# The mixer of the first block as one stream: units of two heads and half of the queries, turning by quarters, token values by transposes

**Profile.** One profiled execution on the slowest core, in us unless ns is written; L12 is line 12 of the kernel. 1 busy time (PEld: TensorE's weight loads), 2 busy tenths in 40 slices (PEclk: granted clock), 3 DMA queues, 4 the chain that ended last, 5 costly groups with the idle time before them and its releaser, 6 DMA issues.

```text
span 4073.0 us, 65470 instructions
## 1 busy us (share of the span) xinstructions
PE 3830.6 (94%) x25779; PEld 3206.1 (79%) x25779; DVE 2171.0 (53%) x3512; ACT 1420.7 (35%) x1998; POOL 1488.4 (37%) x503
## 2 busy tenths in 40 slices
PE   6999989999999996899999998999999899989998
PEld 5888867888888885788886665877778888878887
DVE  6444776444644386657544544777765634433232
ACT  3322343322432234231234443243425433335332
POOL 1433332444434332144332002144447744333442
PEclk9999989999999998899999999899999999999998
DMA  5454423454444341444321000334444432212221
GB/s 180 152 155 135 145 62 117 147 160 131 148 142 147 112 126 43 124 142 146 124 75 28 14 23 23 104 124 124 134 124 142 158 104 68 80 53 83 87 91 60
DMA packets 560079, 441.64 MB, mean 108 GB/s; under 512 B 60396, under 2 KB 558077, under 8 KB 559613
## 3 DMA queue, kind: packets, MB, share of 16 engines
q1 hardware_dynamic: 559869, 438.67, 34.9%
HBM read 431.58 MB, written 2.83 MB: 107 GB/s over the span
## 4 chain that ended last, share of the span: by engine, by line
PE 67%; DVE 14%; issue 11%; ACT 3%; POOL 2%; DMA 2%; SPq 1%; DVEq 0%; ACTq 0%; POOLq 0%
PE ps_all L2292 19%; PE ps_all L2294 19%; PE ps_all L2293 18%; DVE acc L2998 4%; DMA g_raw<-in_w_mod_dram 1%; PE ps_all L1988 1%; PE ps_all L2277 1%; POOL w_lo L874 1%; PE ps_all L2008 1%; ACT w_hi L1422 1%; PE ps_all L2272 1%; PE ps_all L2248 1%; PE ps_all L2273 1%; PE ps_all L2042 1%; PE ps_all L1865 1%
## 5 line engine op out<-in xcount | busy, mean ns | idle before, releaser
L879 POOL TENSOR_TENSOR w_lo<-raw,w_hi 128x2048 fp32r<-128x2048 f32 (+4 forms) x284 | 1198.2, 4220 | 2240.4 <-ACT w_hi L1422 2136.4
L2292 PE MATMUL ps_all<-h_hi,w_hi 128*128 128x512 f32 (+1 forms) x2704 | 1064.7, 394 | 23.2 <-ACT gate_t L1545 11.0
L2293 PE MATMUL ps_all<-h_lo,w_hi 128*128 128x512 f32 (+1 forms) x2704 | 1048.9, 388 | 0.0
L2294 PE MATMUL ps_all<-h_hi,w_lo 128*128 128x512 f32 (+1 forms) x2704 | 1048.9, 388 | 0.0
L1422 ACT ACTIVATE w_hi<-raw 128x2048 fp32r<-128x2048 f32 (+4 forms) x278 | 472.7, 1701 | 1414.3 <-PE ps_all L2294 1293.6
L2292 PEld LDWEIGHTS ps_all<-h_hi,w_hi 128*128 128x128 f32 x2704 | 516.3, 191 | 131.1 <-issue 12.8
L2998 DVE SCALAR_TENSOR_TENSOR acc<-g_raw,c_col,acc 128x256 f32<-128x256 f32 x1104 | 614.7, 624 | 1.7
L2294 PEld LDWEIGHTS ps_all<-h_hi,w_lo 128*128 128x128 f32 x2704 | 515.4, 191 | 104.5
L2293 PEld LDWEIGHTS ps_all<-h_lo,w_hi 128*128 128x128 f32 x2704 | 516.6, 191 | 100.6 <-issue 1.0
L2292 PE MATMUL ps_all<-hid_hi,w_hi 128*128 128x512 f32 (+1 forms) x1282 | 482.5, 376 | 21.2 <-DVE hid_lo L3113 13.8
L2294 PE MATMUL ps_all<-hid_hi,w_lo 128*128 128x512 f32 (+1 forms) x1282 | 475.3, 371 | 0.0
(11 more groups left out here) (414 smaller groups left out, 5370.1 us busy)
## 6 DMA issues: line engine op xcount, KB each, us to landing
raw<-in_w_ffn_gu_dram SPq DMA_DIRECT2D x88, 1024.0 KB, 5.0
g_raw<-in_w_mod_dram SPq DMA_DIRECT2D x72, 1024.0 KB, 4.9
raw<-in_ffn_w_in_dram SPq DMA_DIRECT2D x66, 1024.0 KB, 5.0
g_raw<-in_ada_w_dram SPq DMA_DIRECT2D x48, 1024.0 KB, 5.3
raw<-in_w_ffn_down_dram SPq DMA_DIRECT2D x32, 768.0 KB, 4.8
raw<-in_w_ffn_down_dram SPq DMA_DIRECT2D x32, 640.0 KB, 4.3
raw<-in_ffn_w_out_dram SPq DMA_DIRECT2D x24, 768.0 KB, 4.8
raw<-in_ffn_w_out_dram SPq DMA_DIRECT2D x24, 640.0 KB, 4.5
```

The lines of the kernel that those rows point to most:

```text
L879: nc.gpsimd.tensor_tensor(v(w_lo), v(raw), v(w_hi).bitcast(F32), ALU.subtract).then_inc(sem["w_split_lo"], 1)
L2292: nc.tensor.matmul(o, whi, mhi, start=first, stop=False)
L2293: nc.tensor.matmul(o, whi, mlo, start=False, stop=False)
L2294: return nc.tensor.matmul(o, wlo, mhi, start=False, stop=last)
```

**Starting point.**

| what | value |
|---|---|
| median of three runs | 4064.99 us (4061.95 to 4073.56) |
| profiled execution: its own time | 4074.79 us |
| profiled execution: its span | 4073.0 us |
| TensorE (PE) busy | 3830.6 us, 94% of the span |
| VectorE (DVE) busy | 2171.0 us, 53% |
| ScalarE (ACT) busy | 1420.7 us, 35% |
| GpSimd (POOL) busy | 1488.4 us, 37% |
| mean granted clock of TensorE | 0.968 of full speed |

**Task.**

```python
DEPTH = 2; D_MODEL = 1024; SEQ = 512; HEAD_DIM = 64; N_Q_HEADS = 8; N_KV_HEADS = 2
WINDOW = 128; BLOCK = 128; LRU_WIDTH = CONV_WIDTH = 256

def hybrid_mixer(h, w_in, w_out, sinks, ...):
    proj = h @ w_in                                   # 1024 x 2048
    q, k, v, lx, lg, sb, sc, sx = jnp.split(proj, offs, axis=-1)
    y_attn = sliding_window_attention(q, k, v, sinks) # blocks of 128 queries, 256 keys, ALiBi, sinks
    lx = causal_depthwise_conv(lx, lru_conv_w, lru_conv_b)
    y_lru = jax.nn.gelu(lg) * rg_lru(lx, ...)         # two sigmoid gates, sqrt, linear scan over tokens
    y_sc = sb * causal_depthwise_conv(sc * sx, sc_conv_w)
    y = jnp.concatenate([y_attn, y_lru, y_sc], axis=-1)
    return y @ w_out
```

**Modification.** The projection is split: the panels of the recurrence's input, of keys and values and of the first query pair are projected first, and the other five (the second query pair, the short convolution's three and the gelu's) become ten half-panel fills inside the attention. A unit of attention is now two heads (one of each key group) and two of the four query blocks, again eight units in all. The turning matmul is issued as four quarters of 64 x 64. The values are projected like the other features and then transposed, four 128 x 128 transposes, where before each token tile was projected on its own. Diagonals are made by one instruction instead of four, the maximum comes out negated, the recurrence's second half, the short convolution and four of the matrix-vector products move in between the units, and the output projection takes its rows in another order.

```diff
+MIX_PANELS = ("lx", "kv", "q0", "q1", "sc", "sx", "sb", "lg")
+MIX_FILLS = ((0,), (1,), (2, 3), (4,), (5, 6), (7,), (8,), (9,))
+MIX_SUMS = (1, 3, 4, 5, 6)
+MIX_ORDER = (6, 7, 0, 1, 2, 4, 5, 3)
...
-    diags = sb("diags", [P, 2, 4, P], at=tmp + 8192)
+    diags = sb("diags", [P, 2, 4, P], at=g_raw_at + 8192)
+    vt = sb("vt", [P, S], at=g_raw_at + 12288)
+    ysc = (sb("ysc_hi", [P, 2, S], F32R, at=hid + 24576), sb("ysc_lo", [P, 2, S], F32R, at=hid + 20480))
...
+                for n, k in enumerate(MIX_ORDER):
+                    pool.wait_ge(sem["h_hi"], b["h_hi"] + n + 1)
+                    hi, lo = mix_rows(k)
+                    nc.gpsimd.tensor_tensor(lo, mixed(k), hi.bitcast(F32), ALU.subtract).then_inc(sem["h_ready"], 1)
+                split_lo(ahead(st, 0, 7, True))
...
+        def fill_out(f):
+            j, c = 3 + f // 2, f % 2
+            if c:
+                act.wait_ge(sem["panel_used"], st["p0"] + j + 1)
+            else:
+                act.wait_ge(sem["mix_fill"], b["mix_fill"] + f // 2 + 1)
+            nc.scalar.activation(dest[MIX_PANELS[j]][:, c, :], ps_all[:, 2 + f % 2, :], ACT.Copy).then_inc(sem["in_evac"], 1)
+            if c and j < 7:
+                split_hi(ahead(st, 0, j, True))
...
+        act.wait_ge(sem["v_turned"], b["v_turned"] + 1)
+        nc.scalar.activation(mv[:, :, :].rearrange("p a b -> p (a b)"), ps_s[:, :], ACT.Copy).then_inc(sem["v_in"], 1)
+        evac(2)
         act.wait_ge(sem["lru_t"], b["lru_t"] + 1)
-        evac(5)
         for c in range(2):
             ins = nc.scalar.activation(ga[:, c, :], ga[:, c, :], ACT.Exp, scale=lsp[:, 4 + c:5 + c])
...
+        ins.then_inc(sem["lru_a"], 1)
+        for u in range(NQ):
+            exps(u)
+            if u >= 3 and u % 2:
+                keep(u // 2 - 1)
+            if u == NQ - 1:
+                high(0)
+                high(1)
+            for f in MIX_FILLS[u]:
+                fill_out(f)
+            if u == 0:
+                gate(1, gx, "gate_x_b", "gates_i")
+                act.wait_ge(sem["lru_m"], b["lru_m"] + 1)
+                nc.scalar.activation(lt[:, :, :], lt[:, :, :], ACT.Sqrt, scale=2.0).then_inc(sem["lru_s"], 1)
+            first_copy(u)
+        for n in range(2, 5):
+            high(n)
+        act.wait_ge(sem["in_evac"], b["in_evac"] + 13)
         nc.scalar.activation(lg[:, :, :], lg[:, :, :], ACT.Gelu_apprx_tanh).then_inc(sem["gelu"], 1)
...
+        keep(3)
+        high(5)
+        high(6)
+        high(7)
+        split_hi(ahead(st, 0, 7, True))
...
+        def fill(f):
+            j, c = 3 + f // 2, f % 2
+            if f >= 2:
+
+                pe.wait_ge(sem["in_evac"], b["in_evac"] + f + 2)
+            rows_of(ps_all[:, 2 + f % 2, :], j, c).then_inc(sem["panel_used" if c else "mix_fill"], 1)
...
+                    t = 2 * s + j
+                    for kh in range(2):
+                        for qh in range(2):
+                            ins = nc.tensor.matmul(ps_all[rows_at(kh), 4 + qh, t * HD:(t + 1) * HD], att[rows_at(qh), q, s, j * P + kh * HD:j * P + (kh + 1) * HD],
+                                                   diags[rows_at(qh), q, s, rows_at(qh)], start=True, stop=True)
+                            if (t, kh) == (7, 1):
+                                ins.then_inc(sem[f"at_t{qh}"], 1)
...
+        weights(0)
+        first_panel(st, [ps_g[:, c, :] for c in range(2)]).then_inc(sem["panel_used"], 1)
+        rows_of(ps_u[:, 0, :], 1, 0)
+        rows_of(ps_u[:, 1, :], 1, 1).then_inc(sem["panel_used"], 1)
+        pe.wait_ge(sem["in_evac"], b["in_evac"] + 1)
+        rows_of(ps_g[:, 0, :], 2, 0)
+        gates(0)
+        reduce_gemv(gemvs[0])
+
+        pe.wait_ge(sem["in_evac"], b["in_evac"] + 2)
+        for t in range(4):
+            ins = nc.tensor.transpose(ps_s[:, t * P:(t + 1) * P], vt[:, t * P:(t + 1) * P], ident[:, :])
+        ins.then_inc(sem["v_turned"], 1)
+        rows_of(ps_g[:, 1, :], 2, 1).then_inc(sem["panel_used"], 1)
         scores(0)
-        for h in range(NQ):
-            if h + 1 < NQ:
-                scores(h + 1)
-            if h >= 1:
-                values(h - 1)
-            weigh(h)
-            if h == 2:
-                for n in range(5, len(st["gemvs"])):
-                    reduce_gemv(st["gemvs"][n])
+        for u in range(NQ):
+            for f in MIX_FILLS[u]:
+                fill(f)
+            if u == 0:
+                gates(1)
+
+                pe.wait_ge(sem["gates_i"], b["gates_i"] + 2)
+            if u in MIX_SUMS[:len(gemvs) - 1]:
+                reduce_gemv(gemvs[MIX_SUMS.index(u) + 1])
+            if u + 1 < NQ:
+                scores(u + 1)
+            turn(u)
+            if u:
+                values(u - 1)
         values(NQ - 1)
...
+            V.tensor_tensor(diags[:, q, :, :], ident.rearrange("p (o q) -> p o q", o=1).broadcast_to([P, 4, P]),
+                            su.rearrange("p (n o) -> p n o", o=1).broadcast_to([P, 4, P]), ALU.mult).then_inc(sem["at_p"], 1)
...
+        for u in range(NQ):
+            share(u)
+            if u == 0:
+                mix_gemv(1)
+            elif u == 1:
+                dve.wait_ge(sem["gates_i"], b["gates_i"] + 2)
+                ch.link(V.tensor_tensor(gx[:, :, :], gx[:, :, :], cx[:, :, :], ALU.mult))
+                dve.wait_ge(sem["lru_s"], b["lru_s"] + 1)
+                dve.wait_ge(sem["lru_a"], b["lru_a"] + 1)
+                ch.link(V.memset(lt[:, :, 0:1], 1.0))
+                ch.link(V.tensor_tensor(gx[:, :, :], gx[:, :, :], lt[:, :, :], ALU.mult))
+                for c in range(2):
+                    ch.link(V.tensor_tensor_scan(lx[:, c, :], ga[:, c, :], gx[:, c, :], 0.0, ALU.mult, ALU.add))
+            elif u in (2, 3, 4):
+                mix_gemv(u)
+            elif u == 5:
+                dve.wait_ge(sem["in_evac"], b["in_evac"] + 9)
+                ch.link(V.tensor_tensor(sct[:, :, :], sct[:, :, :], sxt[:, :, :], ALU.mult))
+                for c in range(2):
+                    ch.link(V.tensor_scalar(sxt[:, c, :], sct[:, c, :], cw("sconv_w", 2, c, 3), None, ALU.mult))
+                    for t in (1, 2):
+                        o = sxt[:, c, t:]
+                        ch.link(V.scalar_tensor_tensor(o, sct[:, c, 0:S - t], cw("sconv_w", 2 - t, c, 3), o, ALU.mult, ALU.add))
+            elif u == 6:
+                dve.wait_ge(sem["in_evac"], b["in_evac"] + 11)
+                V.tensor_tensor(sxt[:, :, :], sxt[:, :, :], sbt[:, :, :], ALU.mult).then_inc(sem["y_sc"], 1)
+            if u + 1 < NQ:
+                soften(u + 1)
+            copy(u)
+            if u == 5:
                 for n in range(5, len(st["gemvs"])):
                     mix_gemv(n)
-        copy(NQ - 1)
+        dve.wait_ge(sem["gelu"], b["gelu"] + 1)
+        V.tensor_tensor(lt[:, :, :], lx[:, :, :], lg[:, :, :], ALU.mult).then_inc(sem["y_lru"], 1)
...
```

More of the change, by code:

```diff
@@ L406, in plan_block1 @@
     return steps
+MIX_PANELS = ("lx", "kv", "q0", "q1", "sc", "sx", "sb", "lg")
+MIX_FILLS = ((0,), (1,), (2, 3), (4,), (5, 6), (7,), (8,), (9,))
+MIX_SUMS = (1, 3, 4, 5, 6)
+MIX_ORDER = (6, 7, 0, 1, 2, 4, 5, 3)
 def mixer_step(a, l, gemvs):
     wp = weight_panels(a["w_in"][l])
[L411 removed]
+    starts = {"lx": 768, "kv": 512, "sc": 1536, "sx": 1792, "sb": 1280, "lg": 1024}
     def dma(i, j):
[L414 to L415 removed]
+        name = MIX_PANELS[j]
+        if name in starts:
+            return [(None, wp[:, :, starts[name]:starts[name] + 2 * P])]
         out = []
@@ L419, in dma @@
             for g in range(2):
-                head = g * 4 + 2 * (j - 6) + c
+                head = g * 4 + 2 * int(name[1]) + c
                 out.append((("cols", (2 * c + g) * HD, HD), wp[:, :, head * HD:head * HD + HD]))
@@ L552, in build @@
     sinks = small[:, 0:NQ]
+    nsinks = small[:, NQ:2 * NQ]
     lsp = small[:, 16:16 + 4 * 2]
@@ L621, in build, with mixed, mix_rows @@
     sem = {n: nc.alloc_semaphore(n) for n in names}
+    def mixed(k):
+        return mq[:, k, :] if k < 4 else lt[:, k - 4, :] if k < 6 else sxt[:, k - 6, :]
+    def mix_rows(k, s=slice(0, S)):
+        if k >= 6:
+            return [t[:, k - 6, s] for t in ysc]
+        return [t[:, k * S:(k + 1) * S][:, s] for t in (h_hi, h_lo)]
     def src(st):
@@ L897, in _ @@
             elif st["kind"] == "mixer":
-                for j in range(6):
+                for j in range(7):
                     split_lo(ahead(st, 0, j, True))
[L900 to L904, removed]
+                for n, k in enumerate(MIX_ORDER):
[3 more added lines that the diff above has]
+                split_lo(ahead(st, 0, 7, True))
             elif st["kind"] == "gather":
@@ new lines, in gate, with exps @@
+        def gate(m, to, bias, done):
+            for c in range(2):
+                act.wait_ge(sem["gates_mm"], b["gates_mm"] + m + 1)
+                nc.scalar.activation(to[:, c, :], ps_d[:, c, :], ACT.Sigmoid, bias=bc(bias, c)).then_inc(sem[done], 1)
+        def exps(h):
```

(161 more changed lines are left out.)

93 lines of the change are left out of this document (12 added, 81 removed).

**After the run.** The edit hardly moved the run time (-0.15%).

| | before | after |
|---|---|---|
| median, 20 runs each | 4068.2 us (4061.7 to 4073.6) | 4062.1 us (4057.5 to 4067.1) |
| profiled execution's span | 4073.0 us | 4058.1 us |

The three runs of before that stand further up are among its 20. The ratio is 0.9985, 95% interval 0.9978 to 0.9992. The change takes some 6 us away where 50 us were forecast.

What follows compares the result with a forecast made beforehand. TensorE was taken to bound the kernel, at 94% of the span. A layer's 126 us of work plus 13 us of waits, against 164 us, left about 25 us gained per layer, 50 in all: 4015 us, between 3985 and 4043.

Steps and rivals of the forecast that it cites:

- the prediction's prices for turning and values: Mixer: about 0.8 us less turning in each of eight units, and about 5 us less projection for values by whole rows.
- three panels, ten half-panel fills and eight units: One layer's TensorE work without waits: 33 us, 55 us and 38 us, together 126 us, against 164 us now.
- 4.7: Attention in the mixer: scores, turning and values at about 4.7 us a unit, 38 us a layer.
- Turning by quarters: Attention: another stage turns 8 tiles in 1.16 us by quarters, so about 0.8 us less for each of eight units.
- the 5 us reckoned: Projection: values by whole rows should save about 5 us, by the price of a panel.
- I allow 13 us a layer: Allowance for TensorE's waits on top of the 126 us of work, leaving about 25 us gained in each layer.
- the reciprocal, the gates and the matrix-vector products: Expected waits: 6.6 us reciprocal on VectorE and two gates before the first unit, a matrix-vector product before four units' bias.
- 164 us now: The time of one layer before the change, set against the estimated 126 us without waits.
- The way to the other side: VectorE and ScalarE stretch units to some 19 us, a layer takes 185 us instead of 164: about 4107 us; slower 0.08.
- Panels and fills: Projection work: eight panels took 93 us, so a half-panel is about 5.5 us and ten fills are 55 us.

**Why the prediction was right in its direction and wrong in its size.**

The forecast was 4015 us between 3985 and 4043; 4062.1 us was measured, 6 us less than before instead of 50. The direction came out, but not for the reason given. The change laid five of the eight panels of the projection, as half-panel fills, into TensorE's waits between units of attention (a unit is two heads and half of the queries). Those waits did not shrink: in the first layer's mixer TensorE stood 32.2 us where it had stood 25.0, in the second 40.1 us where it had stood 32.3. What made the mixers 12.5 and 12.9 us shorter was that TensorE was busy for 19.7 and 20.7 us less, nearly twice the 11 us or so that the prediction's prices for turning and values come to. That a saving reckoned too small covered waits reckoned too small was luck.

**The main cause.** GpSimd's subtractions (the low parts of weights and activations) hold VectorE up. Before, most of that fell beside a projection that kept TensorE busy; the change put VectorE's chain between TensorE's pieces, so that TensorE stops with it. With these subtractions cut to a few columns in the mixers, the kernel before took 4047.1 us and the kernel after 4000.2 us: then the change is worth 47 us. With them whole it is worth 6. VectorE lost about the same time to GpSimd in both kernels, 27 and 24 us of busy time in the first layer's mixer, but the mixer's length paid 6.2 us for it before and 27.5 us after (15.8 and 27.1 us in the second layer). Of those 27.5 us, 20 are waits of TensorE that went away, and 7.4 us are busy time at a granted clock of 0.96 instead of 0.91. What stays mixed in this: the cut also makes each panel's low part ready some 4 us sooner, which TensorE waited for directly by 2.4 us in that mixer. It also frees the panel's buffer sooner; but where TensorE waited longest behind a panel, 9.9 us, the panel's buffer had been free since 512.0 us of the span when its load was issued at 548.75, so that was not what the load waited for.

**The work held as a sum, not term by term.** The prediction summed three panels, ten half-panel fills and eight units to 126 us a layer if TensorE never waited. With the subtractions cut, the panels' loads put ahead and the output projection's first load issued earlier, the first layer's mixer took 130.3 us, with 8.5 us of waits left, so 122. But a unit took some 3 us at a granted clock of 1.00 and not 4.7, as scores and values became cheaper too, and the gates' matmuls, the sums of the matrix-vector products and the transposes, 3.9, 2.5 and 0.6 us, were not counted. Turning by quarters took 0.9 to 1.2 us a unit where nothing had stopped it, as in the stage from which the prediction took it. Projecting the values token tile by token tile had taken 10.7 us in the first layer, from 524.12 to 534.79 of the span; by whole rows it is half a panel, 5.5 us, and four transposes, 0.6 us: the 5 us reckoned.

**The step that failed: "I allow 13 us a layer" for waits.** The first layer's mixer took 162.7 us, so the waits and the lower clock were worth some 37 us over the 126. The trace shows over 30 us of waits: 4.3 us for the convolution ahead of the gates, 6.9 us for the second gate, 15.5 us for the diagonals by which VectorE normalises a unit's probabilities. The prediction named the reciprocal, the gates and the matrix-vector products, but priced VectorE's work by the means of the groups and did not ask which of it runs beside GpSimd. A product of two elements a partition took 4.4 us there and a product of 1024 columns 4.9 us, against 0.16 and 1.22 us undisturbed. The mean of 0.8 us that the groups view of before has for seven two-element steps hid one such case, of 4.6 us, among six of 0.17 us.

A second slip made the miss look smaller. The 126 us count the first panel in full, but the "164 us now" beside them are a window from 466 us of the span, inside that panel, which ended at 468.2. From the norm ahead of it, at 455.4, the mixer took 175.2 us. On that footing the prediction's own terms, 126 and 13 us, stand for 36 us a layer and not 25, and it is partly chance that the kernels with the subtractions cut differ by 47 us, near the 50 forecast.

The Trainium skill, "SBUF — State Buffer", section "Who interferes with whom", says that a VectorE instruction with two SBUF inputs contends with a GpSimd instruction that reads SBUF, over ports that are an exclusive lock. The trace agrees: the product's 4.44 us ended with GpSimd's 4.56, which had begun 0.14 us earlier.

**What the prediction did not see: the order of loads.** The sync queue issues weight panels and matrix-vector weights in turn, and a matrix-vector load waits for the product before it. As these products moved between the units, panels came late: ScalarE stood 11.6 us for one in the first layer and 13.5 us in the second, and TensorE 9.9 and 11.4 us behind it. With the panels' loads put ahead of the matrix-vector loads, 4048.8 us were measured, 13 to 16 us less.

**What the prediction left out: the output projection.** It took back 8.2 and 5.6 us. Its sums wait for matrix-vector products whose load waits for the last rows of its input, and these now end later, behind the gelu and behind GpSimd: in the first layer the load was issued 8.7 us after the mixer's end, where it had been 2.7. To load earlier alone gained nothing (4064.7 us), since the product's six steps then took 14.1 us beside GpSimd; with GpSimd's work cut there as well they took 2.5 us, and the output projections were 11.5 and 13.9 us shorter than with the loads moved alone. Beside the whole cut the earlier load does pay: moving both loads then gained 29 us, 14.2 of them in the output projections.

**The way to the other side** that the prediction named, VectorE and ScalarE stretching the units by copies, splits and products queued between them, came true in part: TensorE did stand behind them, but the mixers became 12.5 and 12.9 us shorter and not 21 us longer. Putting VectorE's extra work of a unit behind the next unit's bias made the kernel 7 to 9 us slower (4071.1 us), as it delays the products and with them the panels: ScalarE's longest wait for one grew from 11.6 to 15.6 us.

**The clock.** Panels and fills were priced by a projection that ran at a granted clock of 1.00. The two mixers ran at 0.91 and 0.85, where it was 0.92 and 0.89 before. With most waits away it was 0.99 and 0.94, and the first layer's 1081 matmuls were busy for 121.4 us instead of 130.5.

**What to carry to other kernels.**

Before a stage's work is laid between another's, look up what the other engines do to each other there, and not only how long each is busy: a hold-up that costs little beside a busy TensorE (21 us in the kernel before) is paid for once its chain feeds TensorE (62 us in the kernel after). The same cut in the kernel before and after is what tells a cost that the change exposed from one that was always paid. And where loads of two kinds share a queue, ask what each issue waits for after the move.

**What the hardware showed beyond what was expected.**

VectorE did not stand for the whole of GpSimd's row of instructions: beside subtractions of 1.4 and 4.7 us that followed without a break, steps with two SBUF inputs got through one at a time in between, and six of them, 0.48 us each alone, took 14.1 us. A step of VectorE with one SBUF input and two elements a partition was held too, 4.55 us against 0.17. And the two costs do not add up: moving both loads gained 13 us with GpSimd's work whole and 29 us with it cut, as the output projection's earlier load gains only then.
